# Encoder layer with attention, long convolutions and experts: an order of steps, two attention steps on another engine, unit products, and one scatter's rows

**Profiler page.** The page is one execution under the profiler, slowest core; times in us unless marked ns, Lnnn a source line. Parts: engine busy times, 40 slices in busy tenths (PEclk is TensorE's granted clock), DMA queues, the critical chain, the costliest instruction groups (busy, mean ns, idle before and its releaser), DMA issues.

```text
span 1938.7 us, 25164 instructions
## 1 busy us (share of the span) xinstructions
PE 1829.8 (94%) x9286; PEld 1443.1 (74%) x9286; DVE 1415.3 (73%) x1449; ACT 1200.6 (62%) x1340; POOL 320.4 (17%) x221
## 2 busy tenths in 40 slices
PE   5999999977998999499999999999999999999996
PEld 5989777857998988277777777777777777777774
DVE  4673321117885542689999999999999999999996
ACT  4225566644554321277777777777777777777775
POOL 1223211215653510001001001100000110010010
PEclk9999999988999999699999999999999999999998
DMA  6333212137114662599999999999999999999994
GB/s 187 105 81 95 72 64 83 41 107 189 30 52 142 236 228 108 187 343 355 392 379 374 382 383 379 375 388 373 372 383 384 377 383 375 375 375 391 379 349 175
DMA packets 240392, 506.51 MB, mean 261 GB/s; under 512 B 22081, under 2 KB 56745, under 8 KB 240264
## 3 DMA queue, kind: packets, MB, share of 16 engines
q1 hardware_dynamic: 229640, 484.64, 69.3%
q0 software_dynamic: 10688, 21.03, 4.4%
HBM read 474.64 MB, written 31.41 MB: 261 GB/s over the span
## 4 chain that ended last, share of the span: by engine, by line
PE 64%; DVE 2%; ACT 1%; issue 0%; DMA 0%; POOL 0%; POOLq 0%; DVEq 0%; ACTq 0%
PE bank L245 21%; PE bank L244 21%; PE bank L246 20%; PE bank L2114 2%; PE bank L1913 1%; PE bank L1899 0%; DMA gathered<-ffn_rows,slot_tokens 0%; DVE top_values L1819 0%; DVE top_index L1821 0%; ACT we_hi L2171 0%; DVE affinity L1822 0%; DVE gated L1760 0%; DVE we_lo L2245 0%; POOL out L2106 0%; DVE bank L1761 0%
## 5 line engine op out<-in xcount | busy, mean ns | idle before, releaser
L2245 DVE TENSOR_TENSOR we_lo<-w_ring,we_hi 128x2048 fp32r<-128x2048 f32 x382 | 864.8, 2288 | 72.6 <-ACT we_hi L2171 68.0
L2171 ACT ACTIVATE we_hi<-w_ring 128x2048 fp32r<-128x2048 f32 x380 | 724.4, 1915 | 97.7 <-PE bank L246 97.6
L244 PE MATMUL bank<-we_hi,gathered_turned_hi 128*100 128x512 f32 x1024 | 404.9, 395 | 1.4 <-DVE gathered_turned_lo L2249 1.4
L245 PE MATMUL bank<-we_lo,gathered_turned_hi 128*100 128x512 f32 x1024 | 404.7, 395 | 0.0
L246 PE MATMUL bank<-we_hi,gathered_turned_lo 128*100 128x512 f32 x1024 | 401.9, 392 | 0.0
L244 PEld LDWEIGHTS bank<-we_hi,gathered_turned_hi 128*100 128x100 f32 x1024 | 169.2, 165 | 67.4 <-issue 1.7
L246 PEld LDWEIGHTS bank<-we_hi,gathered_turned_lo 128*100 128x100 f32 x1024 | 169.0, 165 | 66.7
L245 PEld LDWEIGHTS bank<-we_lo,gathered_turned_hi 128*100 128x100 f32 x1024 | 168.8, 165 | 63.7
L244 PE MATMUL bank<-normed_hi,w_hi 128*128 128x400 f32 x544 | 199.2, 366 | 13.1 <-ACT gate_sig L653 6.9
L244 PE MATMUL bank<-we_hi,hidden_turned_hi 128*100 128x512 f32 x512 | 204.5, 399 | 0.0
L245 PE MATMUL bank<-we_lo,hidden_turned_hi 128*100 128x512 f32 x512 | 202.2, 395 | 0.0
(11 more groups left out here) (313 smaller groups left out, 2581.7 us busy)
## 6 DMA issues: line engine op xcount, KB each, us to landing
w_ring<-in_w_exp_gate SPq DMA_DIRECT2D x64, 2048.0 KB, 13.3
w_ring<-in_w_exp_up SPq DMA_DIRECT2D x64, 2048.0 KB, 13.0
w_ring<-in_w_exp_down SPq DMA_DIRECT2D x64, 2048.0 KB, 14.4
w_raw<-in_w_in SPq DMA_DIRECT2D x68, 256.0 KB, 4.2
gate_rows<-gate_sig SPq DMA_DIRECT2D x16, 400.0 KB, 2.5
sig_pair<-gate_rows SPq DMA_DIRECT2D x8, 800.0 KB, 5.5
hy_conv_rows<-u_conv SPq DMA_DIRECT2D x12, 400.5 KB, 3.3
w_out<-in_w_out SPq DMA_DIRECT2D x8, 512.0 KB, 9.2
```

The costliest lines, as they stand in the source:

```text
L244: nc.tensor.matmul(out, whi, xhi, start=first, stop=False)
L245: nc.tensor.matmul(out, whi, xlo, start=False, stop=False)
L2171: act.activation(whi[(2 * k + half) % 4][:, :], ring[k % RING][:, half * HC:(half + 1) * HC], ACT.Copy).then_inc(w_hi, 1)
L2245: nc.vector.tensor_tensor(wlo[u][:, :], ring[k % RING][:, half * HC:(half + 1) * HC], whi[u][:, :].bitcast(F32), ALU.subtract).then_inc(w_ ...
```

**Old kernel.**

| What | Value |
|---|---|
| time, median of 3 runs | 1940.66 us (1940.31 to 1941.03) |
| the profiled execution: own time, span | 1940.42 us, 1938.7 us |
| granted TensorE clock, mean of the span | 0.977 |
| TensorE busy | 1829.8 us (94%) |
| VectorE, ScalarE, GpSimd busy | 1415.3, 1200.6, 320.4 us |
| granted clock, 409 to 413 us (attention, last blocks) | 0.57 |
| granted clock, 440 to 444 us (start of the convolutions) | 0.50 |
| granted clock, 623 to 627 us (start of the merge) | 0.80 |
| granted clock, 819 to 822 and 822 to 826 us (start of the experts) | 0.50, 0.50 |
| first instructions behind the barrier ahead of the merge: ScalarE, TensorE | 620.01, 621.30 us |
| logits: 56 f32 products of 16 columns | 112 TensorE records |

**Computes.**

```python
n = rmsnorm(h)
q, k, v, hy, g_a, g_h = split(n @ w_in)
q, k = rope(q), rope(k)                        # 8 query heads, 2 key heads, 64 wide
a_out = window_attention(q, k, v, sink)        # softmax in blocks of 128 queries
h_out = hyena(hy, filters)                     # order 2: z = gate * (long_conv(z) + skip * z), by FFT of size 2L
h = h + (sig(g_a) * (a_out @ w_attn_up) + sig(g_h) * (h_out @ w_hyena_up)) @ w_out
# 16 experts, each takes its top 66 + 34 tokens of the two sequences
g, idx = top_k(softmax(rmsnorm(h) @ w_router).T, cap)
h = h.at[idx].add(((silu(x @ w_gate) * (x @ w_up)) @ w_down) * g)
y = rmsnorm(h)[:, 16:]
```

**Patch.** It makes five edits. The low parts of turn 0 of the convolutions get an earlier place, and the decay of the third turn's loads come ahead of some row loads. In attention, the last block's division goes from ScalarE to VectorE (one instruction), and the last rotation's sine product goes from GpSimd to VectorE, with its cosine product waiting only for the plain copies. TensorE gets 14 products of the unit matrix with itself ahead of the merge, and 22 ahead of the first gathered rows of the experts. The final scatter of the first output uses 66 rows and not 100.

```diff
+def idle_products(nc, g, bank, n):
+    for _ in range(n):
+        nc.tensor.matmul(g.ps[bank][:, 0:P], g.ident[:, :], g.ident[:, :], start=True, stop=True)
...
+LAST_ROPED = len(ROPED) - 1
...
-                        act.activation(qr[rp % 2][:, k, :], b[:, 0:HALF], ACT.Copy)
+                        first = act.activation(qr[rp % 2][:, k, :], b[:, 0:HALF], ACT.Copy)
+                        if rp == LAST_ROPED:
+                            first.then_inc(plain, 1)
...
-                    if b == nb - 2:
-                        divide(nb - 1)
...
             def rotate(rp):
-                dve.wait_ge(taken, 2 * ROPED[rp] + 2)
+                if rp == LAST_ROPED:
+                    dve.wait_ge(plain, 2)
+                else:
+                    dve.wait_ge(taken, 2 * ROPED[rp] + 2)
                 at = GROUP if rp == 0 else rp - 1
                 nc.vector.tensor_tensor(qr[rp % 2][:, :, :], qr[rp % 2][:, :, :], cosT[:, :, :], ALU.mult).then_inc(rope_own, 1)
+                if rp == LAST_ROPED:
+                    dve.wait_ge(taken, 2 * ROPED[rp] + 2)
+                    nc.vector.tensor_tensor(qs[rp % 2][:, :, :], qs[rp % 2][:, :, :], sinT[:, :, :], ALU.mult).then_inc(rope_sin_done, 1)
...
-                nc.vector.reciprocal(k[0:lq, 5, :], k[0:lq, 1, :]).then_inc(summed, 1)
+                if b < nb - 1:
+                    nc.vector.reciprocal(k[0:lq, 5, :], k[0:lq, 1, :]).then_inc(summed, 1)
+                    return
+                alink(nc.vector.reciprocal(k[0:lq, 5, :], k[0:lq, 1, :]))
+                nk = BLOCKS[b][3]
+                nc.vector.tensor_tensor(s[b % 2][0:lq, :, 0:nk], s[b % 2][0:lq, :, 0:nk],
+                                        k[0:lq, 5, :].unsqueeze(2).broadcast_to([lq, N_HEADS, nk]), ALU.mult).then_inc(divided, 1)
...
-                if a in ROPED:
+                if a in ROPED and a != ROPED[LAST_ROPED]:
...
+FIRST_LOW = -2.2
...
-            steps += [(i + PLACE[k] + t * PLACE_TILE, (k, i, t)) for t in range(MT)]
+            at = FIRST_LOW if (k, i) == ("hlo", 0) else PLACE[k]
+            steps += [(i + at + t * PLACE_TILE, (k, i, t)) for t in range(MT)]
...
-            for i in range(3):
-                decay_in(i)
+            decay_in(0)
+            decay_in(1)
+            vx_load(TURNS[0][0])
+            decay_in(2)
+            for i in range(1, 4):
                 vx_load(TURNS[i][0])
-            vx_load(TURNS[3][0])
...
+        idle_products(nc, g, 7, 14)
         for i in range(NW):
             c, q = divmod(i, 2)
             pe.wait_ge(wh, i + 1)
...
+        pool.wait_ge(fout, 16 * len(out_pieces))
         pool.wait_ge(fo0, 1)
         pool.wait_ge(fo1, 1)
-        pool.wait_ge(fout, 16 * len(out_pieces))
         for q, y in enumerate(g.out):
-            pool.indirect_dma_start(y[0, :, :], bass.IndirectOffsetOnAxis(ap=row_of[q][0:SLOTS, 0:1], axis=0), orow[0:SLOTS, :], None,
+            own = slice(0, CAPS[0] + q * CAPS[1])
+            pool.indirect_dma_start(y[0, :, :], bass.IndirectOffsetOnAxis(ap=row_of[q][own, 0:1], axis=0), orow[own, :], None,
                                     bounds_check=SEQS[q] - 1, oob_is_err=False).then_inc(fput, 16)
...
+        idle_products(nc, g, 7, 22)
         pe.wait_ge(gath, 16)
         turn("x", 0, 0)
```

More of the change, by code:

```diff
@@ L375, in stage_mix @@
      w_hi, w_lo, prod, taken, conv_out, uc_store0, uc_store1, rope_own,
-     rope_sin_done, roped, v_own, pads, taps_turned, taps_out, rope_tab, v_turned, v_out) = S(
+     rope_sin_done, plain, roped, v_own, pads, taps_turned, taps_out, rope_tab, v_turned, v_out) = S(
         "tok_in0 tok_in1 tok_in2 tok_in3 table_set const_in rows_in w_in0 w_in1 w_in2 squared meaned rooted normed n_turned hi_out lo_out "
         "w_hi w_lo prod taken conv_out uc_store0 uc_store1 rope_own "
-        "rope_sin_done roped norm_own pads taps_turned taps_out rope_tab v_turned v_out")
+        "rope_sin_done rope_plain roped norm_own pads taps_turned taps_out rope_tab v_turned v_out")
     filt_in, filt_mm, filt_own, filt_sine = S("filt_in filt_mm filt_own filt_sine")
```

**After the run.** New time over old: 0.9937, so faster.

| Kernel | Median us | Lowest to highest | Ratio to before (95% interval) |
|---|---|---|---|
| before | 1940.63 | 1940.31 to 1941.03 | |
| after | 1928.38 | 1925.81 to 1930.57 | 0.9937 (0.9925 to 0.9948) |

The change makes the kernel 12.25 us faster. The profiled execution took 1930.57 us with a span of 1928.8 us; it is the longest of the four runs, so its trace holds 9.9 us of the gain.

A forecast was written before the change was run, and what follows sets the result against it. The prediction took TensorE, busy 94% of the span, to bound the kernel, so its waits and lower-clock time before and at the expert loop's start count. Terms: -2 - 3.5 - 3.5 - 2 + 1.5 - 0.4 = -9.9, so 1931 us, 1926 to 1937.

The forecast's parts named there:

- The last rotation's sine product moved to VectorE: Attention, rotation's last step: 1.7 us off TensorE's 2.8 us wait, and perhaps a dip of the clock behind it; -2 us.
- "perhaps": Behind the last rotation's wait: a dip of the clock might go too, counted within the -2 us.
- The last block's division moved from ScalarE to VectorE: Last attention block: eight divisions leave ScalarE, -2.8 us; with a shorter stretch at the lower clock, -3.5 us in all.
- Convolutions, turn 0's low parts earlier and the loads reordered: Start of the long convolutions: most of TensorE's 7.6 us wait goes, but only -3.5 us moves, as tables still load.
- turn 1's own chain: Long convolutions: turn 1's chain, started by its decay, where VectorE only waited 3.48 us for TensorE, limits the gain to -3.5.
- 22 unit products ahead of the experts: Before the experts: they fill the 7.0 us wait for gathered rows; first weights' products run at the higher clock; -2 us.
- 14 unit products ahead of the merge: Merge's start: they take 3 to 5.5 us, mostly behind the stage barrier, and push the real work back; +1.5 us.
- The final scatter of the first output with its own 66 rows: Kernel's end: 34 of 100 rows fewer in one of two transfers; -0.4 us.
- The way to slower that the forecast named: Both product sets overrun (+5 together), convolutions' start stays bound by tables' transfers, attention's gain lost: about 1943 us; slower by over 0.2%: 0.04.

**Why the prediction was right, and which terms were mis-sized.**

The forecast was 1931 us, with 1926 to 1937 as the range; 1928.38 us were measured. The sum forecast was -9.9 us, and 12.25 came.

The main cause of the gain is that VectorE took over two short steps of attention on which TensorE stood waiting. With these two edits alone the kernel took 1933.0 us against 1940.63, that is 7.6 of the 12.25 us. Below, "stage" means the stretch of the traces in which an edit acts, from one shared instruction to the next, against the same stretch of the kernel before.

**The last rotation's sine product moved to VectorE, forecast -2, measured -3.2** (the stage was 6.24 us shorter with both attention edits and 3.01 with the division alone; the times of these two kernels, 1933.0 and 1936.19 us, are 7.6 and 5.6 us under the kernel before as timed beside each, and put it at 2.0). The wait itself shrank as forecast, from 2.8 to 1.1 us. Mis-sized was the clock: behind the wait of 2.8 us the granted clock of 212 to 216 us was 0.62 (0.59 with the rotation put back), behind 1.1 us it was 1.00, which is worth the other 1.5 us. The forecast had only a "perhaps" for it.

**The last block's division moved from ScalarE to VectorE, forecast -3.5, measured -4.5.** TensorE's wait for the gate tile fell from 3.6 to 0.6 us, 3.0 by the stage, and the clock behind it stayed at 1.00 instead of 0.57, which gave 1.5 us and not the 0.7 of the forecast. Together these two terms hold most of the 2.35 us by which the sum fell short.

**Convolutions, turn 0's low parts earlier and the loads reordered, forecast -3.5, measured about -3.0.** That most of the 7.6 us wait would not turn into time was right. The reason was wrong in part. The forecast made turn 1's own chain the limit, and read VectorE's wait of 3.48 us for TensorE as its own; that wait stands ahead of turn 2's product with its decay. Turn 1's came without a wait after the change (at 427.01 us; 3.62 us of waiting for its decay before). Turn 2's came 17.6 us behind VectorE's first instruction of the stage, where it had been 20.4: the 3.48 us went, but it now waited 2.17 us for its decay to land. Turn 1's low parts and turn 0's turned rows stand behind it on VectorE, as turn 0's low parts had stood behind turn 1's decay, and TensorE's new wait of 2.9 us is for them. Another new one, of 2.8 us, is for spectra on ScalarE, behind a step that had waited 4.67 us for GpSimd. So 8.4 us of waiting for low parts went (11.2 to 2.8) and 5.7 came back. From turn 2's product to the end of the stage all eight traces take 14.5 us. Two subtractions in it, 0.68 us long elsewhere, take 4.00 and 5.29 us while GpSimd runs without a gap; they took 3.77 and 5.30 before, so they are not what changed. In the mean of four traces with the two edits against four without, the stage was 3.05 us shorter; the whole kernel's median was only 0.9 us higher without them (1929.23 us), inside its spread.

**22 unit products ahead of the experts, forecast -2, measured -2.5** (the mean of four traces with them against four without). They took 6.89 us in a hole of 7.0, as forecast, in the trace of the kernel after; in the other three traces with the 22 they took 7.25, 7.55 and 7.71 us, and in the longest of these the transposes of the gathered rows began 0.4 us late. Where the clock stayed up behind them the stretch gained 2.0 to 3.4 us, where it fell again 0.8. Up to the first expert's hidden rows, where the 22 act, the same means differ by 2.1 us; the rest came later in the loop. Without the 22 the kernel took 1931.31 us, 2.9 more, which the spread of about 5 us does not prove.

**14 unit products ahead of the merge, forecast +1.5, measured +1.4.** The hole is mostly the barrier: the first unit product starts at 609.04 us, within 0.02 us of ScalarE's first instruction, and the merge's first product at 613.66, 4.6 us behind ScalarE's, where it was 1.3 us before. The higher clock pays back part: without the 14 the first 14 to 16 products of the merge ran at the lower clock, 0.33 us apart and not 0.18, and with them none did. With 28 products in place of the 14 the stretch took 4.0 us more again, and the kernel 1931.9 us. The time without the 14, 1927.72 us, cannot be told from 1928.38; the cost rests on the stage readings (2.63 us in the mean of three traces with them, 1.23 in three changed kernels without), and on the doubling.

**The final scatter of the first output with its own 66 rows, forecast -0.4, measured -0.2.** The last stretch was 0.23 to 0.29 us shorter with it and 0.01 to 0.10 without: the issue on GpSimd took 0.99 us with 66 rows and 1.04 with 100, so hardly any of it goes by rows.

The terms as measured add up to -12.0 us. Two stretches told below, 0.9 us shorter and 1.2 us longer, come on top; 12.25 us came in the medians.

The way to slower that the forecast named, both sets of products overrunning and attention's gain lost at the tables' transfers, did not happen: the 22 overran by about 0.4 us at most, and the attention stages keep their 7.7 us in every trace with both attention edits.

The traces show one more thing, which no single edit explains: the stretch from the merge to the slots was 1.15 to 1.35 us longer in the three changed kernels without the 14 products than in the kernel before. In the trace of before only nine products of the merge ran at the lower clock, in these three 14 to 16; five to seven more, 0.33 us apart and not 0.18, are 0.8 to 1.1 us of it. Why the clock rose later there stays open. The two stretches of TensorE below lie equally far behind the merge's first product, 2.7 us, first in before, then without the 14:

```profile
624.00:626.00 2.00, 2.00 (x11) 0.85 0.82 237
```

```profile
612.00:614.00 2.00, 2.00 (x7) 0.50 0.90 296
```

Two things stay open. The stretch between the start of the convolutions and the merge was 0.7 to 1.0 us shorter in all changed kernels, even with the division alone; no run isolates it. And the kernel after spreads over 4.8 us in four runs, where the kernel before spread over 0.7 in its four, and over 2.7 and 2.9 in the eight and thirteen runs beside the experiments. The traces show pieces that differ between runs of the same instructions: the clock behind the 22 products (0.57 once, 1.00 three times), and the convolutions' start (-2.8 to -3.6 us), which goes with VectorE's wait ahead of turn 2's product (2.17 us at -2.8, 1.34 at -3.6). They do not show what decides these.

**What to carry to other kernels.**

A wait of TensorE in a dense stage can cost more than its length: the waits of 2.8 and 3.6 us cost about 1.5 us each in the clock behind them here, so price both. Unit products that raise the clock paid in a hole whose whole length was TensorE's own, the 7.0 us wait for the gathered rows. Behind a barrier, which holds TensorE too, they started late and pushed real work back. And when a wait has two causes in sequence, look for the second before counting the first: here 8.4 us of waiting less made 3.0 us of time, as the low parts of the next turn stood behind a later load in the same way.

**What the runs showed of the hardware.**

- The granted clock fell behind a wait of 2.8 us (0.62, 0.59) and of 3.6 us (0.57), not behind one of 1.1 or 0.6 us (1.00). With the same instructions it fell once (0.57, at 813 us in the kernel after) and stayed up in three other traces (1.00) behind a wait of 1.5 us. The Trainium skill, TensorE: Matmul & The Clock Gate, section "What's actually happening", says that the point at which the clock changes varies between runs of the same kernel. It says so of the rise; the traces agree there (9, 14 and 16 products at the lower clock in kernels whose merge has the same instructions), and show it for the fall as well.
- A product of the unit matrix in f32 leaves two records, and took 4.86 us / 14 = 0.35 and 6.89 / 22 = 0.31 us in the mean of both clock levels. At the lower level alone 11 records fill 2 us (804 to 806 us in the kernel after), which makes 0.36 us a product, and at the higher 20 (806 to 808 us in the kernel without the 14), which makes 0.20: the estimates were 0.4 and 0.2.
- A subtraction on VectorE with both inputs in SBUF took 4.00 us (at 437.89) and 5.29 us (at 444.51) while GpSimd ran a chain of short instructions, and 0.68 us otherwise. The Trainium skill, SBUF — State Buffer, section "Who interferes with whom", says that such an instruction and a GpSimd instruction that reads SBUF exclude each other. The traces agree, and show that the wait can span several GpSimd instructions: the subtraction at 437.89 ended at 441.89, and of GpSimd's six below the last, during which it ended, took 1.19 us and not 0.74:

```profile
437.85 0.72 POOL L315 TENSOR_TENSOR wout_sum_diff<-filt_wout 64x256 f32<-64x256 f32 x1
438.54 0.72 POOL L316 TENSOR_TENSOR wout_sum_diff<-filt_wout 64x256 f32<-64x256 f32 x1
439.22 0.72 POOL L1115 TENSOR_TENSOR taps_sum_diff<-taps_ahead_back 128x256 f32<-128x256 f32 x1
439.91 0.73 POOL L1116 TENSOR_TENSOR taps_sum_diff<-taps_ahead_back 128x256 f32<-128x256 f32 x1
440.60 0.74 POOL L1130 TENSOR_TENSOR v_x_folded<-v_x 128x265 f32<-128x265 f32 x1
441.31 1.19 POOL L1131 TENSOR_TENSOR v_x_folded<-v_x 128x265 f32<-128x265 f32 x1
```
